# Seven block products instead of eight for the gate and up projections of a decoder layer

### Which function is being tuned?

```python
def rmsnorm(x, g):
    xf = x.astype(jnp.float32)
    y = xf * lax.rsqrt(jnp.mean(xf * xf, axis=-1, keepdims=True) + RMS_EPS)
    return (y * g.astype(jnp.float32)).astype(x.dtype)

def swiglu_ffn(h, wg, wu, wd):
    return (jax.nn.silu(h @ wg) * (h @ wu)) @ wd

        fp = swiglu_ffn(rmsnorm(yp, ffn_pre_gain[layer]), w_ffn_gate[layer], w_ffn_up[layer], w_ffn_down[layer])
        yp = yp + rmsnorm(fp, ffn_post_gain[layer])
```

### What was edited?

For chunks 2 to 21 the gate and up projections of the first two token groups are computed as one 2x2 by 2x2 block product in Strassen's form (Winograd's variant). The blocks of the left side are the low and high half of the depth of gate (A11, A12) and up (A21, A22) weights; those of the right side are the same halves of the two groups' normalised tokens. Seven products of 12 matmuls (P1 to P7) replace eight. The third group keeps its plain products (G2G, G2U). Groups are now 340, 340 and 348 columns.

Four sums of token blocks are made once (GpSimd in place, then split by ScalarE and VectorE). Four sums of weight blocks are made for every chunk by VectorE in the raw buffers and split by ScalarE and GpSimd, which now handle half blocks. VectorE joins the products in seven additions, with banks and the hidden buffer as places. The token sums and weight sums lie where the residual lay: it is stored to DRAM at the start of the block and read back after the last product that uses them. The convolution's taps move from the parameter tile to one of their own.

```diff
@@ -1072,12 +1078,17 @@
...
+FFN_SEQ = [("gate", 0), ("up", 0), ("gate", 1), ("up", 1), ("up", FIRST_UNIT)]
+FFN_SEQ += [x for f in range(FIRST_UNIT, FC) for x in (("down", f - 2), ("gate", f), ("up", f + 1) if f < LAST_UNIT else ("down", FC - 2))]
+FFN_SEQ += [("down", FC - 1)]
@@ -1176,18 +1187,53 @@
...
+LOW_K, HIGH_K = slice(0, HALF), slice(HALF, DC)
...
+PARTS = ("A21", "A22", "S1", "A11", "S2", "A12", "S3", "S4")
+SUM_PARTS = ("S2", "S1", "S3", "S4")
+WEIGHT_SUMS = ("S1", "S3", "S2", "S4")
+TOKEN_SUMS, TOKEN_SPLITS = ("T3", "T1", "T2", "T4"), ("T3", "T2", "T4", "T1")
+UNIT = ("P1", "P6", "P5", "P7", "G2U", "P4", "G2G", "P2", "P3")
+UNIT_AT_END = ("P1", "P6", "P5", "P7", "G2U", "P4", "P3", "P2", "G2G")
+USED_BY = {"S2": "P6", "S1": "P5", "S3": "P7", "S4": "P3"}
+LAST_USE = {"A11": "G2G", "A21": "G2U", "A22": "P4", "A12": "P2"}
+JOINED, JOINED_AT_END = ("U2", "U3", "W", "C22", "C21", "C11", "C12"), ("U2", "U3", "W", "C22", "C21", "C12", "C11")
@@ -1237,38 +1300,80 @@
...
+        def raw_part(part, f):
+            gate, up = (c.raw[block_at[what, f] % RAW] for what in ("gate", "up"))
+            return {"A11": gate[:, LOW_K, :], "A12": gate[:, HIGH_K, :], "A21": up[:, LOW_K, :], "A22": up[:, HIGH_K, :],
+                    "S2": gate[:, LOW_K, :], "S4": gate[:, HIGH_K, :], "S3": up[:, LOW_K, :], "S1": up[:, HIGH_K, :]}[part]
+        def part_place(part, f):
+            if part in SUM_PARTS:
+                return sum_ring[(len(SUM_PARTS) * (f - FIRST_UNIT) + SUM_PARTS.index(part)) % len(sum_ring)]
+            s, k = (GATE_SLOT if part[1] == "1" else UP_SLOT), (LOW_K if part[2] == "1" else HIGH_K)
+            return c.w_hi[s][:, k, :], c.w_lo[s][:, k, :]
...
         def _(sp):
-            for n in range(2, BLOCKS + QC):
+            for n in range(2, BLOCKS):
+                stream.load(sp, n)
+            sp.wait_ge(unit_done, unit_count(LAST_UNIT, "P3"))
+            for g in range(G):
+                sp.dma_start(c.y[:, :, c.groups[g]], t["spill"][:, :, c.groups[g]]).then_inc(y_back[g], 16)
+            for n in range(BLOCKS, BLOCKS + QC):
@@ -1303,7 +1408,75 @@
...
+            def product(f, part, x, bank, first=True, last=True):
+                hi, lo = part_place(part, f)
+                x_hi, x_lo = x
+                pe.wait_ge(part_lo, part_count(f, part))
+                for k in range(HALF):
+                    pe.matmul(bank, hi[:, k, :], x_hi(k), start=(first and k == 0), stop=False)
+                    pe.matmul(bank, hi[:, k, :], x_lo(k), start=False, stop=False)
+                    mm = pe.matmul(bank, lo[:, k, :], x_hi(k), start=False, stop=(last and k == HALF - 1))
+                return mm
+            def unit(f):
+                a, b, cc, d = (x[:, 0:PAIR] for x in (bank_a, bank_b, bank_c, side))
+                n = c.widths[LATE_GROUP]
+                gate_late, up_late = gate_bank[LATE_GROUP][:, 0:n], up_bank[LATE_GROUP][:, 0:n]
+                for what in unit_order(f):
+                    if what == "P1":
+                        if f == FIRST_UNIT:
+                            pe.wait_ge(silu_done, count(silu_groups, f - 1, G0))
+                        else:
+                            pe.wait_ge(joined, joined_count(f - 1, "C11"))
+                        mm = product(f, "A11", operand(LOW_K, G0), a)
+                    elif what == "P2":
+                        pe.wait_ge(first_kept, f - FIRST_UNIT + 1)
+                        mm = product(f, "A12", operand(HIGH_K, G0), a)
+                    elif what == "P6":
+                        if f == FIRST_UNIT:
+                            pe.wait_ge(sum_lo, token_split_count("T2"))
+                        pe.wait_ge(hidden_set, count(hidden_groups, f - 1, G0))
+                        mm = product(f, "S2", token_sum("T2"), b)
...
+                    elif what == "P3":
+                        pe.wait_ge(joined, joined_count(f, "U3"))
+                        mm = product(f, "S4", operand(HIGH_K, G1), d)
+                    elif what == "G2G":
+                        pe.wait_ge(gate_scaled, f)
+                        product(f, "A11", operand(LOW_K, LATE_GROUP), gate_late, True, False)
+                        mm = product(f, "A12", operand(HIGH_K, LATE_GROUP), gate_late, False, True)
+                    else:
+                        pe.wait_ge(hidden_set, count(hidden_groups, f - 1, LATE_GROUP))
+                        product(f, "A21", operand(LOW_K, LATE_GROUP), up_late, True, False)
+                        mm = product(f, "A22", operand(HIGH_K, LATE_GROUP), up_late, False, True)
+                    mm.then_inc(unit_done, 1)
+            for f, g in order:
                 if f == 0 and g:
                     norm.wait_group(pe, g)
@@ -1363,9 +1530,49 @@
...
+            def keep_first(f):
+                act.wait_ge(unit_done, unit_count(f, "P1"))
+                act.wait_ge(hid_lo_set, count(split_groups, f - 1, G0))
...
+            def part_high(part, f):
+                if part in SUM_PARTS:
+                    act.wait_ge(weights_summed, weight_sum_count(f, part))
+                    i = len(SUM_PARTS) * (f - FIRST_UNIT) + SUM_PARTS.index(part) - len(sum_ring)
+                    if i >= 0:
+                        act.wait_ge(unit_done, unit_count(FIRST_UNIT + i // len(SUM_PARTS), USED_BY[SUM_PARTS[i % len(SUM_PARTS)]]))
+                    else:
+                        act.wait_ge(y_spilled, 16)
+                else:
...
+                        act.wait_ge(unit_done, unit_count(f - 1, LAST_USE[part]))
+                act.copy(part_place(part, f)[0], raw_part(part, f)).then_inc(part_hi, 1)
+            def token_sum_high(what):
+                act.wait_ge(tokens_summed, token_sum_count(what))
+                if what == "T2":
+                    act.wait_ge(y_spilled, 16)
...
+                    act.wait_ge(up_done, at[1, G1] + 1)
+                act.copy(sum_hi_at[what], sum_raw[what]).then_inc(sum_hi, 1)
@@ -1382,29 +1589,55 @@
             norm.high(act, 2)
             split(0, 1)
             norm.square(act, 2)
+            act.dma_start(t["spill"], c.y[:]).then_inc(y_spilled, 16)
...
+            for f in range(FIRST_UNIT, LAST_UNIT):
+                keep_first(f)
+                part_high("S4", f)
+                high(block_at["down", f - 1])
+                for part in ("A21", "A22", "S1", "A11"):
+                    part_high(part, f + 1)
+                silu(f, LATE_GROUP)
+                part_high("S2", f + 1)
+                if f % 2:
+                    split(f, LATE_GROUP)
+                silu_in_place(f, G0)
+                part_high("A12", f + 1)
+                if f % 2:
+                    split(f, G0)
+                part_high("S3", f + 1)
+                silu_in_place(f, G1)
+                if f % 2:
+                    split(f, G1)
+                else:
+                    for g in split_groups(f):
+                        split(f, g)
@@ -1427,21 +1660,48 @@
...
+            def part_low(part, f):
+                hi, lo = part_place(part, f)
+                pool.wait_ge(part_hi, part_count(f, part))
+                pool.tensor_tensor(lo, raw_part(part, f), hi.bitcast(F32), ALU.subtract).then_inc(part_lo, 1)
...
+            norm.wait_unit(pool, 0)
+            pool.tensor_tensor(b22, b22, b12, ALU.subtract).then_inc(tokens_summed, 1)
+            pool.tensor_tensor(b12, b12, b11, ALU.subtract).then_inc(tokens_summed, 1)
+            pool.wait_ge(tokens_summed, token_sum_count("T1"))
+            pool.tensor_tensor(b11, b22, b11, ALU.add).then_inc(tokens_summed, 1)
+            pool.wait_ge(tokens_summed, token_sum_count("T2"))
+            pool.tensor_tensor(b21, b21, b11, ALU.subtract).then_inc(tokens_summed, 1)
+            for part in PARTS[:PARTS.index("S4")]:
+                part_low(part, FIRST_UNIT)
+            low("down", 0)
+            for f in range(FIRST_UNIT, LAST_UNIT):
+                part_low("S4", f)
+                low("down", f - 1)
+                for part in PARTS[:PARTS.index("S4")]:
+                    part_low(part, f + 1)
+            part_low("S4", LAST_UNIT)
+            low("down", LAST_UNIT - 1)
+            low("down", LAST_UNIT)
@@ -1451,28 +1711,100 @@
...
+            def join(what, f):
+                a, b, cc, d = (x[:, 0:PAIR] for x in (bank_a, bank_b, bank_c, side))
+                first, second, between = hidden[:, pair0], hidden[:, pair1], hidden[:, 2 * PAIR:3 * PAIR]
+                if what == "U2":
+                    dve.wait_ge(unit_done, unit_count(f, "P6"))
+                    dve.wait_ge(first_kept, f - FIRST_UNIT + 1)
+                    dve.wait_ge(hid_lo_set, count(split_groups, f - 1, G1))
+                    ins = dve.tensor_tensor(second, b, first, ALU.add)
+                elif what == "U3":
+                    dve.wait_ge(unit_done, unit_count(f, "P7"))
+                    dve.wait_ge(joined, joined_count(f, "U2"))
```

(171 more changed lines are left out.)

194 lines of the change are left out of this document (144 added, 50 removed).

### What did one profiled run look like?

One profiled execution on the slowest core, in us unless ns is written; L12 is line 12 of the kernel. 1 busy time (PEld: TensorE's weight loads), 2 busy tenths in 40 slices (PEclk: granted clock), 3 DMA queues, 4 the chain that ended last, 5 costly groups with the idle time before them and its releaser, 6 DMA issues. The chain is left out here.

```text
span 1556.9 us, 21832 instructions; the slowest of 8 cores (1534.2 to 1556.9 us)
## 1 busy us (share of the span) xinstructions
PE 1469.4 (94%) x9196; PEld 1398.0 (90%) x9196; DVE 639.9 (41%) x1034; ACT 393.9 (25%) x632; POOL 416.7 (27%) x204
## 2 busy tenths in 40 slices
PE   6999999898799999999999999999998779888998
PEld 6999999898799999999999999999987666458998
DVE  4598986226742323132232313223265542202112
ACT  6345325424531111202112020211233232211101
POOL 4479942513231212313121131312425010000000
PEclk9999999999999999999999999999999988777999
DMA  6101110400120201202020120202200344018891
GB/s 182 55 28 55 41 55 0 112 1 19 51 68 15 68 28 55 67 20 77 15 68 28 55 68 28 69 19 63 55 14 14 111 143 173 2 55 270 248 288 47
DMA packets 119758, 110.14 MB, mean 71 GB/s; under 512 B 6952, under 2 KB 110213, under 8 KB 119277
## 3 DMA queue, kind: packets, MB, share of 16 engines
q1 hardware_dynamic: 119229, 103.50, 22.5%
q0 software_dynamic: 432, 5.24, 1.0%
HBM read 106.74 MB, written 1.99 MB: 70 GB/s over the span
## 5 line engine op out<-in xcount | busy, mean ns | idle before, releaser
L324 POOL TENSOR_TENSOR w_lo<-w_raw,w_hi 128x1024 fp32r<-128x1024 f32 x82 | 202.9, 2475 | 603.4 <-ACT w_hi L319 596.9
L63 PE MATMUL gate_bank<-operand_hi,w_hi 128*128 128x344 f32 (+1 forms) x560 | 180.2, 322 | 11.0 <-DVE operand_lo L246 4.2
L64 PE MATMUL gate_bank<-operand_lo,w_hi 128*128 128x344 f32 (+1 forms) x560 | 180.2, 322 | 0.0
L65 PE MATMUL gate_bank<-operand_hi,w_lo 128*128 128x344 f32 (+1 forms) x560 | 179.8, 321 | 0.0
L63 PE MATMUL up_bank<-operand_hi,w_hi 128*128 128x344 f32 (+1 forms) x536 | 171.6, 320 | 3.0 <-DVE operand_lo L251 3.0
L64 PE MATMUL up_bank<-operand_lo,w_hi 128*128 128x344 f32 (+1 forms) x536 | 171.3, 320 | 0.0
L65 PE MATMUL up_bank<-operand_hi,w_lo 128*128 128x344 f32 (+1 forms) x536 | 170.9, 319 | 0.0
L63 PE MATMUL proj<-operand_hi,w_hi 128*128 128x344 f32 (+1 forms) x480 | 155.4, 324 | 4.0 <-POOL operand_lo L733 4.0
L64 PE MATMUL proj<-operand_lo,w_hi 128*128 128x344 f32 (+1 forms) x480 | 154.7, 322 | 0.0
L65 PE MATMUL proj<-operand_hi,w_lo 128*128 128x344 f32 (+1 forms) x480 | 154.4, 322 | 0.0
L1488 DVE TENSOR_TENSOR summed<-summed,down_bank 128x344 f32<-128x344 f32 (+1 forms) x224 | 114.5, 511 | 96.1 <-PE down_bank L65 96.1
(11 more groups left out here) (385 smaller groups left out, 2926.6 us busy)
## 6 DMA issues: line engine op xcount, KB each, us to landing
w_raw<-in_w_ffn_gate SPq DMA_DIRECT2D x22, 512.0 KB, 4.6
w_raw<-in_w_ffn_up SPq DMA_DIRECT2D x22, 512.0 KB, 4.2
w_raw<-in_w_ffn_down SPq DMA_DIRECT2D x22, 512.0 KB, 3.6
w_gate<-in_w_ffn_gate SPq DMA_DIRECT2D x11, 1024.0 KB, 9.1
w_up<-in_w_ffn_up SPq DMA_DIRECT2D x11, 1024.0 KB, 11.9
w_down<-in_w_ffn_down SPq DMA_DIRECT2D x11, 1024.0 KB, 14.0
w_raw<-in_w_in_conv SPq DMA_DIRECT2D x20, 512.0 KB, 3.8
a_prompt<-in_x_prompt SPq DMA_DIRECT2D x8, 512.0 KB, 8.0
```

The source lines that it names most:

```text
L63: pe.matmul(out, w_hi(k), x_hi(k), start=(k == 0), stop=False)
L64: pe.matmul(out, w_hi(k), x_lo(k), start=False, stop=False)
L65: mm = pe.matmul(out, w_lo(k), x_hi(k), start=False, stop=(k == chunks - 1))
L324: pool.tensor_tensor(self.c.w_lo[s][:], self.c.raw[r][:], self.c.w_hi[s][:].bitcast(F32), ALU.subtract).then_inc(self.lo_set, 1)
```

### How fast was the old version?

| | before |
|---|---|
| time, median (us) | 1547.97 |
| profiled execution: time / span of its slowest core (us) | 1558.66 / 1556.9 |
| TensorE busy | 1469.4 us (94%) |
| VectorE / ScalarE / GpSimd busy | 41% / 25% / 27% |
| a 1 MB weight load, issue to landing (median) | 9.1 us |
| highest DMA rate in a fortieth of the span | 288 GB/s |

### What happened to the run time?

The kernel now needs 1.6% more time.

1573.22 us median against 1548.45 for the kernel before; the ratio is 1.016, 95% interval 1.0132 to 1.0187: about 25 us lost where 13 were forecast as gained. The profiled execution of the changed kernel took 1575.64 us. Runs in which one die ran at a lower clock are left out of all ratios; the core followed through the traces is core 2.

A forecast was written before the change was run, and what follows sets the result against it. The prediction took TensorE to bound the stage: 37.6 us of matmuls saved, less 17 at seams and 9 at the start, plus 2 at the end, about 13 us gained, giving 1534 us, range 1513 to 1557.

The forecast's parts named there:

- the seams: Ends of the 20 chunks: TensorE waits about 1 us at each of several points, 15 to 20 us over twenty seams.
- the start: Before the first chunks: token sums and first weight sums wait for the residual's store, 5 to 15 us lost.
- the end: After the last chunk: may gain 2 us, since the last group finishes behind down products.
- TensorE's work: Gate and up projections: 12 of 144 matmuls fewer in each of 20 chunks, 240 x 0.1565 = 37.6 us saved.
- if TensorE stays fed: Condition on the 37.6 us saved in the 20 chunks: TensorE, busy for all 200 us before, must not wait.
- VectorE's chain: Chunk end: scaling, SiLU, two multiplications and two weight sums precede the join; about 4.4 us against 3.8 of products left.
- added work: Each 20.7 us chunk: GpSimd's subtractions take 12 us, VectorE's joins and weight sums add 6.4; fits by sum.
- the residual's store: Block start: 4.2 MB go out behind a square ending about 427 us and land at about 443 to 455.
- a total that fits: Per 20.7 us chunk: VectorE's seven joins and four weight sums add 6.4 us, which fits by sum.

### Why was the prediction wrong?

**The main cause.** The saved matmuls did not become time, because at the end of every chunk (a seam) TensorE waits for VectorE: after odd chunks for the additions that join the seven products and so free the next product's bank, after even ones for the first additions of the down products. The token sums delay the first chunk besides. The 240 matmuls that the change removes are worth 37.6 us (240 x 0.1565); issued again, as a second copy of each chunk's last product, they cost only 3.4 us, because they fill the waits. 37.6 us saved, about 41 lost in the 20 chunks, 19 at their start and 2 behind them: 24 of the 25 us that the kernel got slower.

Predicted were 1534 us, at most 1557; measured were 1573. Of the forecast's sum, a gain of 13 us, the seams were short by 24 us, the start by 10 and the end by 4.

**TensorE's work: right in size.** The pitch inside products hardly moved (spacing 0.1576 us, 0.1568 before, together some 3 us). What failed is the condition "if TensorE stays fed".

**The seams: the step that failed most.** The prediction put 15 to 20 us on twenty seams, about 1 us each. Spacing of TensorE's products above the pitch shows 2.1 us after an odd chunk (1.34, 0.43 and three slow restarts of 0.1) and 1.9 on average after an even one: 9 x 2.1 + 10 x 1.9, and 3 for the pitch, is 41 us. The mechanism was named (the joins stand late in VectorE's queue) and its size halved, for two reasons that runs showed:
- VectorE's scaling of the third group behind SiLU took 0.50 us in the chunks before the change, and the forecast of 4.4 us for VectorE's chain (from the end of the third group's gate product to the join that the next chunk waits for; 4.9 us after the odd chunk shown below) leaves room for no more. It takes 1.26 us on average, because both its operands lie in SBUF while GpSimd subtracts half blocks. With SiLU's result in PSUM it took 0.52, the odd seam's wait fell from 1.2 to 0.3 us, and the 20 chunks got 12 to 14 us shorter on cores at full clock. The Trainium skill, page "SBUF — State Buffer", section "Who interferes with whom", states that a VectorE instruction with two SBUF inputs contends with a GpSimd instruction that reads SBUF, and one with at most one SBUF input, outside the 2-port performance modes, does not. The traces agree: the joins, with one operand in PSUM, stayed at 0.50 to 0.52 us.
- After even chunks two weight sums stand ahead of the first addition of down products. With these behind the additions, the wait at the third down product fell from 1.2 to 2.4 us to 0.8 or less (1.4 once), and the 20 chunks got 7 to 9 us shorter.

The trace of the kernel before held the first reason once, ahead of the chunks; here it is beside the same operation in an odd chunk of the changed kernel:
```profile
443.67 2.42 DVE L1462 TENSOR_TENSOR hidden<-hidden,ffn_rstd 128x340 f32<-128x340 f32 x1 [1.01 <-ACT hidden L1359]
```
```profile
443.33 2.40 POOL L324 TENSOR_TENSOR w_lo<-w_raw,w_hi 128x1024 fp32r<-128x1024 f32 x1 [5.31 <-ACT w_hi L319]
```
```profile
599.76 1.49 DVE L1726 TENSOR_TENSOR hidden<-hidden,ffn_rstd 128x348 f32<-128x348 f32 x1 [0.59 <-ACT hidden L1526]
```
```profile
599.58 1.29 POOL L1666 TENSOR_TENSOR w_lo<-w_raw,w_hi 128x512 fp32r<-128x512 f32 x1
```
Both times the scaling ends 0.37 to 0.38 us after GpSimd's subtraction does. So it is in all 20 cases of the changed kernel in which GpSimd was at a subtraction when the scaling began (once after the next subtraction), whether that had just begun or was nearly done: VectorE's operation lasts until GpSimd's ends.

The chain after an even chunk, in VectorE's timeline of the changed kernel; TensorE is at the third down product from 626.9 and starts it at 629.42:
```profile
621.20 0.69 DVE L1791 TENSOR_TENSOR w_raw<-w_raw 128x512 f32<-128x512 f32 x1 [2.97 <-POOL w_lo L1666]
621.81 0.51 DVE L1721 TENSOR_TENSOR hidden<-gate_bank,ffn_rstd 128x348 f32<-128x348 f32 x1
623.50 0.80 DVE L1726 TENSOR_TENSOR hidden<-hidden,ffn_rstd 128x348 f32<-128x348 f32 x1 [1.18 <-ACT hidden L1526]
...
625.49 0.69 DVE L1793 TENSOR_TENSOR w_raw<-w_raw 128x512 f32<-128x512 f32 x1 [0.57 <-POOL w_lo L1666]
626.10 0.69 DVE L1796 TENSOR_TENSOR w_raw<-w_raw 128x512 f32<-128x512 f32 x1
626.70 0.51 DVE L1778 TENSOR_TENSOR hidden<-gate_bank,hidden 128x340 f32<-128x340 f32 x1
...
628.77 0.92 DVE L1821 TENSOR_TENSOR summed<-summed,down_bank 128x340 f32<-128x340 f32 x2
```
Twice VectorE waits for GpSimd here, whose added work the prediction had only summed (12 us of a 20.7 us chunk). The first of these waits costs little, since the third group's gate product ends only at about 621.5; the second stands in the chain.

**The start: wrong cause, half the size.** 5 to 15 us were put on the residual's store, which was to go out behind a square at 427 us and land at about 443 to 455. (The two figures named for it, 9.1 us for 1 MB and 288 GB/s, give about 464 and 442.) It was issued at 423.56, ahead of the square, took 12.3 us and was in DRAM 11 us before anyone waited for it. The 19 us lost come from the token sums that GpSimd makes and ScalarE and VectorE split:
- 9.5 us because VectorE's low split of the third group's tokens took 13.66 us beside the sums instead of 4.05;
- 7 us because the next SiLU of the third group stood behind the token splits in VectorE's queue;
- 2 us because TensorE, after waiting 6.35 us for that SiLU, had a granted clock of 0.50 from 456 to 461 us, the lower of its two levels (1.2 GHz, not 2.4), and the 24 matmuls behind the wait took 6.0 us instead of 3.8.

When the sums waited until that split was done, VectorE's next long operation, the fold of the squares, took 8.15 us beside them instead of 2.52, and only 2.6 us came back; with the SiLU ahead of the splits too, 3.7 came back on the same core. Whether another engine for the sums would return more was not tried.

**The end.** 2 us of gain were expected; it is 1.7 us longer, and no run isolates why.

**The account closes** for the chunks: with SiLU's result in PSUM and the even chunks' weight sums behind the additions they take 664.6 us, 16 less than the 680.7 before the change. With the SiLU ahead of the token splits as well the kernel takes 0.997 of the time before the change (0.9932 to 1.0009). What is left of the loss is the start, and 21 us in the chunks, of which TensorE's list of waits still shows 9.5.

### What carries over to other kernels?

Before removing work from the engine that is never idle, follow the queue of the engine that must answer at the end of each step: a total that fits (VectorE at 50%) says nothing of a result that stands seventh in its queue. Cost an operation with both operands in SBUF at its time beside GpSimd's new work, not at its old one. Putting the removed work back in the place of the wait is a cheap test: if it is nearly free, the saving was never time.

### What was not expected of the hardware?

VectorE's eight small operations (0.5 us each alone) took 13.66 us beside four GpSimd operations of about 3.2 us, and its scaling behind SiLU 1.26 us instead of 0.50 in the chunks; the operations with one operand in PSUM did not slow down. TensorE's clock fell as well: during the wait of 13.14 us it went to the lower of its two levels (1.2 instead of 2.4 GHz; the granted clock from 438 to 444 us is 0.50), and the 24 matmuls of 348 columns behind the wait took 6.3 us where 24 such take 3.8 later (before the change, behind a wait of 4.23 us, the 24 of 340 columns took 5.4). The stretch, first before the change and then after it, shows a mean granted clock (the third column from the end) of 0.97 and 0.83:
```profile
420.00:480.00 60.00, 55.41 (x339) 54.29 (x339) 28.70 (x47) 18.81 (x28) 12.70 (x6) 0.97 0.15 44
```
```profile
420.00:480.00 60.00, 38.57 (x209) 37.14 (x208) 39.11 (x37) 24.92 (x36) 30.29 (x15) 0.83 0.28 97
```
